# Two token tiles share each block of w_in, and a third tile's gate projections move ahead of the first output projection

**Profile.** One profiled execution on the slowest core, in us unless ns is written; L12 is line 12 of the kernel. 1 busy time (PEld: TensorE's weight loads), 2 busy tenths in 40 slices (PEclk: granted clock), 3 DMA queues, 4 the chain that ended last, 5 costly groups with the idle time before them and its releaser, 6 DMA issues.

```text
span 920.8 us, 15658 instructions; the slowest of 8 cores (907.9 to 920.8 us)
## 1 busy us (share of the span) xinstructions
PE 843.1 (92%) x5452; PEld 451.6 (49%) x5452; DVE 400.6 (44%) x736; ACT 327.4 (36%) x558; POOL 214.2 (23%) x304
## 2 busy tenths in 40 slices
PE   2797999979799998999969999999999999999994
PEld 1344656535454444455535544544555545555552
DVE  1665654575857986622213511323223322334212
ACT  1346564657528743311113312232222311332111
POOL 3186353635486000241000111111111111000000
PEclk9989999989899999999989999999999999999998
DMA  7987652525147701889960695347644594001001
GB/s 148 265 169 185 148 153 80 176 43 137 24 69 107 122 1 75 174 156 152 172 118 1 117 193 82 58 69 150 143 75 68 79 215 71 12 1 75 1 1 72
DMA packets 34364, 95.71 MB, mean 104 GB/s; under 512 B 4304, under 2 KB 9936, under 8 KB 32336
## 3 DMA queue, kind: packets, MB, share of 16 engines
q0 software_dynamic: 22608, 52.05, 37.4%
q1 hardware_dynamic: 10672, 36.23, 11.8%
q10 hardware_dynamic: 1008, 6.44, 2.2%
HBM read 121.84 MB, written 17.23 MB: 151 GB/s over the span
## 4 chain that ended last, share of the span: by engine, by line
PE 77%; DMA 9%; DVE 5%; issue 3%; ACT 3%; another core or an unknown queue 1%; POOL 0%; SPq 0%; DVEq 0%; ACTq 0%; POOLq 0%
PE ps L583 48%; PE ps L739 17%; PE ps L626 5%; PE ps L638 3%; DMA arena<-w_in 2%; DMA arena<-ck 2%; DVE arena L1040 2%; PE ps L668 2%; DMA arena<-x 1%; DMA arena<-cv 1%; DMA arena<-w_o 1%; DMA arena<-arena 1%; PE ps L761 1%; ACT arena L876 1%
## 5 line engine op out<-in xcount | busy, mean ns | idle before, releaser
L583 PE MATMUL ps<-arena 128*128 128x416 bf16 (+3 forms) x2800 | 520.4, 343 | 22.2 <-DVE arena L1066 12.0
L583 PEld LDWEIGHTS ps<-arena 128*128 128x128 bf16 x2800 | 263.7, 98 | 253.2 <-issue 34.7
L1279 DVE TENSOR_TENSOR arena<-ps,arena 128x416 bf16<-128x416 f32 (+1 forms) x110 | 64.7, 589 | 239.8 <-PE ps L583 215.8
L739 PE MATMUL ps<-arena 128*128 128x416 bf16 (+1 forms) x880 | 160.1, 340 | 7.4 <-DMA arena<-w_down 7.4
L1021 ACT ACTIVATE arena<-ps 128x416 f32<-128x416 f32 (+1 forms) x110 | 56.6, 515 | 256.4 <-PE ps L583 237.5
L739 PEld LDWEIGHTS ps<-arena 128*128 128x128 bf16 x880 | 85.2, 98 | 76.4 <-issue 11.7
L626 PE MATMUL ps<-arena 128*128 128x416 bf16 (+1 forms) x480 | 97.3, 361 | 27.4 <-DMA arena<-w_in 20.8
L1040 DVE SCALAR_TENSOR_TENSOR arena<-arena 128x416 bf16<-128x416 f32 (+9 forms) x160 | 92.9, 642 | 19.2 <-ACT arena L834 15.3
L626 PEld LDWEIGHTS ps<-arena 128*128 128x128 bf16 x480 | 49.0, 103 | 73.8 <-issue 43.3
L1286 DVE TENSOR_TENSOR arena<-arena,ps 128x416 f32<-128x416 f32 (+1 forms) x40 | 23.0, 583 | 108.4 <-PE ps L739 108.4
L1028 ACT ACTIVATE arena<-arena 128x416 bf16<-128x416 f32 (+1 forms) x40 | 20.8, 543 | 137.5 <-DVE arena L1286 87.9
(11 more groups left out here) (110 smaller groups left out, 536.7 us busy)
## 6 DMA issues: line engine op xcount, KB each, us to landing
arena<-w_gu POOLq DMA_DIRECT2D x44, 256.0 KB, 15.7
arena<-arena SPq DMA_DIRECT2D x40, 223.0 KB, 7.7
arena<-ck POOLq DMA_DIRECT2D x32, 256.0 KB, 4.0
arena<-cv POOLq DMA_DIRECT2D x32, 256.0 KB, 4.1
y<-arena SPq DMA_DIRECT2D x8, 832.0 KB, 6.6
arena<-w_down POOLq DMA_DIRECT2D x2, 2048.0 KB, 63.2
arena<-x ACTq DMA_DIRECT2D x2, 1664.0 KB, 10.4
x<-arena SPq DMA_DIRECT2D x2, 1664.0 KB, 6.9
```

What stands on the lines that cost most here:

```text
L583: ins = e.matmul(out=out, lhsT=l, rhs=r, start=(n == 0), stop=(n == len(pairs) - 1))
L739: ins = e.matmul(out=b[:, 0:n], lhsT=dn[j][:, 128 * d:128 * d + 128], rhs=inter[:, j, 0:n], start=(j == 0), stop=(j == NJ - 1))
L1279: e.tensor_tensor(out=inter[:, j, 0:n], in0=psf(("gu", f, j, 1))[:, 0:n], in1=sgv[:, 0:n], op=ALU.mult).then_inc(*dv.up(("free", "gu", f, ...
```

**Starting point.**

| what | before |
|---|---|
| median of 3 executions | 930.4 us (923.18 to 930.62) |
| the profiled execution: its time / its slowest core's span | 922.33 / 920.8 us |
| TensorE matmuls busy | 843.1 us, 92% of the span |
| VectorE / ScalarE / GpSimd busy | 400.6 / 327.4 / 214.2 us |
| the chain that ended last: TensorE / DMA / VectorE / issue / ScalarE | 77% / 9% / 5% / 3% / 3% |
| mean granted TensorE clock, all cores | 0.974 to 0.981 of full speed |

**Task.**

```python
def layer(x, pool_hist, conv_hist, start_pos, mk, mv, g_mix, w_in, ...):
    h = rmsnorm(x, g_mix)
    u = h @ w_in
    a = u[..., :POOL_WIDTH]
    val = u[..., POOL_WIDTH:POOL_WIDTH + CONV_CH]
    gate = u[..., POOL_WIDTH + CONV_CH:]
    glu = val * jax.nn.sigmoid(gate)
    a_ext = jnp.concatenate([pool_hist, a], axis=1)
    g_ext = jnp.concatenate([conv_hist, glu], axis=1)
    ya = pool_mixer(a_ext, start_pos, pool_map_w, pool_map_b, pool_scale)
    yb = conv_mixer(g_ext, conv_dw_w, conv_dw_b, conv_ln_g, conv_ln_b)
    x = x + jnp.concatenate([ya, yb], axis=-1) @ w_out
    x = x + cross_attn(rmsnorm(x, g_attn), mk, mv, w_q, w_o)
    h = rmsnorm(x, g_ffn)
    x = x + (jax.nn.silu(h @ w_gate) * (h @ w_up)) @ w_down
```

**Modification.** The list of steps is written anew for tiles 0 to 2. Tiles 0 and 1 now go through the blocks of `w_in` in turn, block by block, and their `a` projections follow. The convolution of tile 0, then the gate and value projections of tile 2, and then `pm` and `wo` of tile 0 come after that. Tile 1 gets its own buffers for h, g, a and the norm factor (`h_of`, `g_of`, `a_of`, `rs1_of`), which lie where the memory tokens, their normalised form and tile 3's x are loaded later; those loads and writes wait for them. Tile 1's x is now loaded by SyncE's queue right after tile 0's. The evacuation of a g/v pair from PSUM is a step of its own (`ev`), the shifted copies of g another (`shift`), and the convolution weights are built in four steps instead of one. GpSimd issues the loads of `wmap` and `w_out` after the first channel group of tile 0's pooling. Tiles 3 and 4 keep their order. The amount of arithmetic is the same, but for small copies of the history columns.

```diff
@@ -114,126 +114,177 @@
     yield ("rs",) + k
 
 
+def first_steps():
 
     yield "sq", "n1", 0, 0
     yield "sq", "n1", 0, 1
     yield "load", "boot"
+    for k in range(8):
+        yield "h", 0, k
+    yield "g", 0, 0
+    yield from norm_steps(("n1", 0))
+    yield "v", 0, 0
+    yield "sq", "n1", 1, 0
+    for k in range(4):
+        yield "h", 1, k
+    yield "ev", 0, 0
+    for k in range(4, 8):
+        yield "h", 1, k
+    yield "sq", "n1", 1, 1
+    yield "tree", "n1", 1
+    yield "g", 1, 0
+    yield "v", 1, 0
+    yield "g", 0, 1
+    yield "sum", "n1", 1
+    yield "v", 0, 1
+    yield "rs", "n1", 1
+    yield "ev", 1, 0
+    for t in range(2):
+        yield "tanh", t, 0
+        yield "glu", t, 0
+    for c in range(1, 4):
+        for t in range(2):
+            if (t, c) != (0, 1):
+                yield "g", t, c
+                yield "v", t, c
+            yield "ev", t, c
+            yield "tanh", t, c
+            yield "glu", t, c
+            if t == 0 and c % 2 == 1:
+                yield "shift", 0, c // 2
+            if (t, c) in ((1, 1), (0, 2), (1, 2)):
+                yield "cw", ((1, 1), (0, 2), (1, 2)).index((t, c))
+        if c == 2:
+            yield "load", "x2"
+    yield "cw", 3
+    for t in range(2):
+        for c in range(4):
+            yield "a", t, c
+    yield "sq", "n1", 2, 0
+    yield "sq", "n1", 2, 1
+    yield from norm_steps(("n1", 2))
+    for k in range(8):
+        yield "h", 2, k
+    yield "pool", 0
+    yield "pool", 1
+    yield "conv", 0
+    yield "load", "mem"
+    yield "shift", 1, 0
+    yield "shift", 1, 1
+
+
+def second_steps():
+
+    for c in range(4):
+        yield "g", 2, c
+        if c == 1:
+            yield "lnsum", 0
+        yield "v", 2, c
+        yield "tanh", 2, c
+        yield "glu", 2, c
+        if c == 1:
+            yield "ln", 0
+    yield "silu", 0
+    yield "memsq",
+    yield "pm", 0
+    for j in range(8):
+        yield "wo", 0, j
+        if j == 5:
+            yield "memsum",
+            yield "rs", "mem", 0
+    yield "conv", 1
+    yield "shift", 2, 0
+    yield "shift", 2, 1
+    for k in range(4):
+        yield "mn", k
+    for c in range(4):
+        yield "a", 2, c
+        if c == 1:
+            yield "lnsum", 1
+    yield "pool", 2
+    yield "ln", 1
+    for k in range(4, 8):
+        yield "mn", k
+    yield "silu", 1
+    yield "pm", 1
+    yield "load", "x3"
+    yield "kv", 0, 0
+    yield "kv", 0, 1
+    for j in range(8):
+        yield "wo", 1, j
+        if j == 2:
+            yield "sq", "n1", 3, 0
+            yield "sq", "n1", 3, 1
+        if j == 3:
+            yield "kv", 0, 2
+        if j == 5:
+            yield "tree", "n1", 3
+    yield "sum", "n1", 3
+    yield "rs", "n1", 3
+    for k in range(8):
+        yield "h", 3, k
+    yield "kv", 0, 3
+    yield "conv", 2
+    for i in range(4):
+        yield "kv", 1, i
+
+
+def mixer_steps():
+
+    yield from first_steps()
+    yield from second_steps()
+    for t in (3, 4):
...
@@ -502,6 +553,11 @@
         glv = at(211816, 736, F32, "p (c t) -> p c t", c=4)
         tmp16 = at(212616, 64, F32)
 
+        h_of = [h, at(55808, 6656, BF16, "p (k t) -> p k t", k=8), h, h, h]
+        g_of = [g, at(64000, 3584, BF16, "p (c t) -> p c t", c=4), g, g, g]
+        a_of = [a, at(15872, 6896, F32, "p (c t) -> p c t", c=4), a, a, a]
+        rs1_of = [rs1, at(22768, 1664, F32), rs1, rs1, rs1]
+
         Kp = at(68608, 16384, BF16, "p (f m) -> p f m", f=8)
         h2 = [at(o, 8192, BF16, "p (k t) -> p k t", k=8) for o in (84992, 156672)]
         PT = [at(93184 + 8192 * i, 8192, BF16, "p (m t) -> p m t", m=8) for i in range(2)]
@@ -561,7 +617,7 @@
             return {"n1": sqn, "n2": sq2, "n3": sqf, "fin": sqf}[kind]
 
         def rsbuf(kind, i):
-            b = {"n1": rs1, "n2": rs2[i % 4], "n3": rsf, "fin": rsf, "mem": rsm, "n2s": rss}[kind]
+            b = {"n1": rs1_of[i % NT], "n2": rs2[i % 4], "n3": rsf, "fin": rsf, "mem": rsm, "n2s": rss}[kind]
             return b[:, 0:ncols(kind, i)]
 
         s_slot = {("s_" + p[0],) + p[1:]: r for r, p in enumerate(sample_pieces())}
...
@@ -623,7 +679,7 @@
                     for k in range(8):
                         if what == "g" and c == 0:
                             e.wait_ge(*dv.at(("h", t, k)))
-                        ins = e.matmul(out=out, lhsT=w_in[:, j, k, :], rhs=h[:, k, 0:n], start=(k == 0), stop=(k == 7))
+                        ins = e.matmul(out=out, lhsT=w_in[:, j, k, :], rhs=h_of[t][:, k, 0:n], start=(k == 0), stop=(k == 7))
                     ins.then_inc(*mm.up(st))
                 elif what == "conv":
                     t = st[1]
...
@@ -841,14 +897,13 @@
                 if what == "load":
                     if st[1] == "boot":
                         load(d_boot, 0, boot, boot_d)
-                    elif st[1] == "x1":
-                        for i in range(2):
-                            load(d_x[1][i], 0, X[1][:, 4 * i:4 * i + 4, :], xtile(x_d, 1, 4 * i, 4 * i + 4))
                     elif st[1] == "x2":
                         load(d_x[2][0], 0, X[2], xtile(x_d, 2))
                     elif st[1] == "mem":
+                        e.wait_ge(*mm.at(("a", 1, 3)))
                         load(d_mem, 0, memv, mem_d)
                     elif st[1] == "x3":
+                        e.wait_ge(*gp.at(("pool", 1, 3)))
                         load(d_x[3][0], 0, X[3], xtile(x_d, 3))
                 elif what == "sq":
                     _, kind, i, hh = st
...
@@ -886,14 +941,14 @@
                 elif what == "tanh":
                     _, t, c = st
                     n = NCOL[t]
-                    tg = tgv[c % 2][:, 0:n]
+                    tg = tgv[(t if t < RAW else c) % 2][:, 0:n]
...
@@ -1088,6 +1144,10 @@
                 elif what == "mn":
                     k = st[1]
                     e.wait_ge(*ac.at(("rs", "mem", 0)))
+                    if k == 0:
+                        for i in range(2):
+                            e.wait_ge(*d_sh[i].at((1, 3)))
+                        e.wait_ge(*dv.at(("gh", 2)))
                     scaled(mnt[:, k, :], memv[:, k, :], ccol(C_GMEM + k), rsm, ("mn", k))
                 elif what == "h2" and st[1] != 1:
                     _, b, k = st
@@ -1110,28 +1170,31 @@
                     elif k == 0:
                         e.wait_ge(*dv.at(("h2s",)))
                     scaled(h3[:, k, 0:n], xf(f)[:, k, :], ccol(C_GFFN + k), rsf[:, 0:n], st)
-                elif what == "tanh" and st[1] < RAW:
+                elif what == "ev":
                     _, t, c = st
                     n = NCOL[t]
                     e.wait_ge(*ac.at(("rs", "n1", t)))
-                    for key, out, done in ((("g", t, c), tgv[c % 2], ("gs", t, c)), (("v", t, c), vs[c % 2], ("vs", t, c))):
+                    for key, out, done in ((("g", t, c), tgv[t], ("gs", t, c)), (("v", t, c), vs[t], ("vs", t, c))):
                         e.wait_ge(*mm.at(key))
-                        e.tensor_tensor(out=out[:, 0:n], in0=psf(key)[:, 0:n], in1=rs1[:, 0:n], op=ALU.mult).then_inc(
+                        e.tensor_tensor(out=out[:, 0:n], in0=psf(key)[:, 0:n], in1=rs1_of[t][:, 0:n], op=ALU.mult).then_inc(
                             *dv.up(("free",) + key, done))
                 elif what == "glu":
                     _, t, c = st
                     n = NCOL[t]
-                    if c == 0 and t > 0:
+                    if t == 1:
+                        e.wait_ge(*dv.at(("glu", 0, c)))
+                        e.tensor_copy(out=g_of[1][:, c, 0:30], in_=g[:, c, NPR[0]:NPR[0] + 30]).then_inc(*dv.up(("gh1", c)))
+                    elif t > 1 and c == 0:
                         for i in range(2):
-                            e.wait_ge(*d_sh[i].at((t - 1, 3)))
+                            e.wait_ge(*d_sh[i].at((t - 1 if t > 2 else 0, 3)))
                         e.wait_ge(*dv.at(("glu", t - 1, 3)))
-                        e.tensor_copy(out=g[:, :, 0:30], in_=g[:, :, NPR[t - 1]:NPR[t - 1] + 30]).then_inc(*dv.up(("gh", t)))
+                        e.tensor_copy(out=g[:, :, 0:30], in_=g_of[t - 1][:, :, NPR[t - 1]:NPR[t - 1] + 30]).then_inc(*dv.up(("gh", t)))
                         e.wait_ge(*dv.at(("gh", t)))
                     e.wait_ge(*ac.at(("tanh", t, c)))
-                    tg = tgv[c % 2]
+                    tg = tgv[(t if t < RAW else c) % 2]
                     if t < RAW:
                         e.wait_ge(*dv.at(("vs", t, c)))
-                        e.scalar_tensor_tensor(out=g[:, c, 30:30 + n], in0=tg[:, 0:n], scalar=1.0, in1=vs[c % 2][:, 0:n], op0=ALU.add,
+                        e.scalar_tensor_tensor(out=g_of[t][:, c, 30:30 + n], in0=tg[:, 0:n], scalar=1.0, in1=vs[t][:, 0:n], op0=ALU.add,
                                                op1=ALU.mult).then_inc(*dv.up(("glu", t, c)))
                     else:
                         vv = psf(("v", t, c))
...
                     e.memset(g, 0.0)
```

(90 more changed lines are left out.)

19 lines of the change are left out of this document (8 added, 11 removed).

**Outcome.** New time over old: 1.0066, so slower.

The changed kernel is slower. Its median is 932.41 us (20 runs) beside 925.98 us (20 runs) for the kernel before on the same chips; the ratio is 1.0066 with a 95% interval of 1.0045 to 1.0086, so about 6 us. All ratios leave out executions in which the cores of one die ran at a lower clock and took longer, so they need not be the quotient of the two medians. The profiled execution took 930.71 us, with a span of 929.2 us on its slowest core (core 1); before it was 922.33 and 920.8 us.

The account below looks back on a forecast made before the run. TensorE was taken to bound the kernel, with waits in its first 80 us. Waits filled (-16), clock (-2), tile 1's x (+4) and pooling (+3) gave -11 us, from 930.4 to 919 us, range 905 to 929.

Parts of the forecast that it names:

- The waits that two tiles per block should fill: TensorE's waits in the first 80 us, without the first load: the change fills them, a gain of 16.0 us.
- The new wait for tile 1's x: Between the first blocks of w_in: tile 1's x comes ahead of later blocks, so TensorE stands some 4 us.
- The 3.8 us for ScalarE: Ahead of the first output projection: a 3.8 us wait for ScalarE's convolution output, which the change can fill.
- The 2.7 us for a PSUM bank: In the first 80 us: a 2.7 us wait for a bank the gate product frees late, which the change can fill.
- GpSimd's pooling of tile 0: Behind both tiles' evacuations: starts near 50 us, ends near 76, later than TensorE wants the map; about 3 us lost.
- The clock: Around the early stalls: a granted clock of 0.77 cost about 4 us, of which half, 2 us, comes back.
- tile 2's gates cover the latency of convolution and norm: In the first stage: tile 2's gates keep TensorE busy during this latency; no separate size given.
- nothing later takes the gain back: In the later tiles: they keep their order, so the 11 us gain should stay.
- the strongest way to the slow side: First two output projections: late pooling and w_out, w_k loads make TensorE stand 10 us at each; about 938 us.

**Why the prediction was wrong.**

The prediction was 919 us, 11 us less than 930.4 us, which was the median of three executions; over twenty the kernel before took 925.98 us. The changed kernel did not become 11 us faster but 6 us slower. Point by point:

The waits that two tiles per block should fill (16.0 us for w_in, tile 1's h, a PSUM bank and an evacuation) went away as foreseen, apart from the evacuation. In the first 66 us the changed kernel gets 9.8 us ahead of the one before. The new wait for tile 1's x was put at 4 us and took 3.7 us on the slowest core, and less on the seven others. A wait of 3.1 us for tile 2's sum of squares, ahead of tile 0's convolution, was not in the sum.

Two of these waits had been misread. The 3.8 us for ScalarE were not for the output of the convolution: the line waited for (L943) evacuates the pooling map, and the waits stood ahead of both output projections, 2.96 us at tile 0's and 0.83 us at tile 1's. The 2.7 us for a PSUM bank were not for the gate product: the line (L1201) is VectorE's subtraction of the mean in tile 0's norm. Both belong to the chain of convolution, norm, silu and map. So 6.5 of the 16.0 us showed that this chain was not fully covered in the kernel before, and were counted as a gain.

GpSimd's pooling of tile 0 was put down for 3 us of wait. It ran from 51.7 to 79.4 us, and TensorE reached the map of tile 0 at 80.9 us without a wait for it. The term was 0.

The clock was to give 2 us back. It gave nothing that can be seen: the time of TensorE up to tile 3's gates, without its waits, was 121.2 us before and 121.6 us after in the median of the eight cores. What was won early was lost again behind the new waits.

The step that failed is the statement that tile 2's gates cover the latency of convolution and norm, and that nothing later takes the gain back. These gates are 11.6 us of matmul, and they can cover one chain only. In the kernel before they stood, with 7 us of K projections, between tile 1's convolution and tile 1's output projection. The change spent them ahead of tile 0's output projection, and moved the K projections behind tile 1's map. Tile 1's chain of norm, silu and map was then covered by only 5.7 us of `a` projection. In addition half of the memory tokens' normalisation was placed behind this norm in the list, so the K projections, which could have filled the gap, were held up as well: TensorE stood for 10.2 us. Ahead of tile 0's output projection it still stood for 6.3 us, of which 1.9 us are a square of the memory tokens that the change had put ahead of the map's evacuation on ScalarE. Behind each the clock was low (0.83 and 0.74 in the stretches of 20 us around them). The 72 matmuls behind the 6.3 us wait took 14.57 us, and 12.30 us in a kernel without it; the 32 behind the 10.2 us wait took 5.53 us, and 3.67 us without it.

The main cause of the measured outcome is this order of the work between tile 0's convolution and tile 3's gates: it uncovers the chains ahead of the two output projections, and on the slowest core waits of 25.2 us stand where there were 16.0 us (22.9 and 15.8 us in the medians of the cores). With the shared pass kept and only this order changed, so that K projections and tile 1's convolution cover the chains again, the time went from 1.0066 to 0.9990 of the kernel before (intervals 1.0045 to 1.0086 and 0.9961 to 1.0019), and tile 3's gates from 158.3 back to 149.6 us, where they were 149.9. With only the memory tokens written ahead of the norm, the time went to 1.0028. With the K projections put back behind tile 1's convolution it was 1.0035, and with tile 1's norm and tile 0's map moved forward besides 1.0027. These three can't be told apart in time, so how the 7 us divide among the single edits stays open. With tile 2's gates put back behind tile 1's convolution, and both tiles still sharing w_in, it was 1.0164; late loads of w_v, 7.3 us of wait on the slowest core, are a part of that, so this kernel doesn't show what the gates' place alone is worth.

That the strongest way to the slow side had been put as late pooling and late weight loads was wrong in its cause: neither held up an output projection in the changed kernel. The uncovered chain could have been seen before the run by laying each tile's chain (convolution, norm sums, norm, silu, map) beside the matmuls that the new list has between its two ends. In the kernel before the trace gives that chain from 113.0 us, the end of tile 1's norm sums, to 127.25 us, the start of its output projection: some 14 us, and already one in which TensorE waited 0.8 us.

VectorE and ScalarE take their work in the order of the list: in the changed kernel four small blocks of the memory tokens (1.67 us for the four before them) stood from 111.45 to 122.37 us behind a norm with which they have nothing in common. The Trainium skill says so too (PSUM — Partial Sum Buffer, section "Engine vs sequencer instructions": these queues are "strict FIFO"), and the trace agrees.

**What to carry to other kernels.**

Work that hides a latency is used up where it is placed. When a change moves such work forward, list for each later wait what now stands between the start and the end of its chain, in us, before counting the gain in front. In a list that every engine walks in order, place a short step that others need ahead of any step that may wait, and first of all the one that keeps the filler ready. The gain of a first stage counts only if the lead survives to a later common point: compare the start of one and the same later matmul in both traces.

**What the hardware showed that was not expected.**

The same VectorE instruction took more than twice as long while GpSimd was at work. Four blocks of `mn` (128x256, two float32 inputs) took 1.67 us at 109.78 us, when GpSimd was idle but for their end, and 3.82 us at 122.37 us, when it was pooling. Of the eight blocks the shortest took 0.47 us, the median 0.48 us and the longest 1.34 us. GpSimd's timeline in the changed kernel:

```profile
111.29 0.92 POOL L1443 TENSOR_TENSOR arena<-arena 128x430 f32<-128x430 f32 x1 [7.56 <-ACT arena L987]
...
122.37 1.06 POOL L1456 TENSOR_TENSOR arena<-arena 128x416 bf16<-128x416 f32 x1
123.70 3.24 POOL L1443 TENSOR_TENSOR arena<-arena 128x430 f32<-128x430 f32 x3 [0.27 <-POOL arena L1456]
```

By the difference of these two times, 2.15 us of the 10.2 us wait came from this overlap; that is an estimate, as no run kept GpSimd idle there. In the kernel with all memory tokens written ahead of the norm the eight blocks were written from 109.22 us on, with GpSimd busy for only 0.92 us of it, and took 3.90 us together, as long as the last four in the changed kernel. The Trainium skill (SBUF — State Buffer, section "SBUF: two separate sides") says that a VectorE operation with two SBUF inputs and a GpSimd operation that reads SBUF hold a shared pair of ports in turn, each for its whole instruction. The trace agrees in that single blocks took up to 1.34 us, where the median is 0.48 us; it doesn't show which engine held the ports.
